# Thirty-six float32r products with unread results, placed before the closing transposes of a two-layer recurrent decoder step

**Trace summary.** How to read it: one execution, slowest core, us unless ns; L and a number is a source line. 1 busy time by engine, 2 the same in 40 slices (tenths; PEclk the granted TensorE clock), 3 DMA queues, 4 the chain that set the end, 5 groups by cost and what they waited for, 6 DMA issues and landing times.

```text
span 2197.7 us, 45097 instructions
## 1 busy us (share of the span) xinstructions
PE 2177.3 (99%) x19584; PEld 2128.0 (97%) x19584; DVE 897.2 (41%) x1367; ACT 793.2 (36%) x1483; POOL 952.8 (43%) x801
## 2 busy tenths in 40 slices
PE   8999999999999999999999999999999999999999
PEld 8999999999899999999999999999998899999998
DVE  7332301666457733321263332027654675333113
ACT  5333322534344532332253333235243545333222
POOL 4744444533325544444444444444332345444442
PEclk9999999999999999999999999999999999999999
DMA  4333323322233332323233333333224143333232
GB/s 128 98 88 91 99 87 90 84 70 68 60 92 103 93 90 87 88 83 91 81 94 89 87 88 99 91 86 84 69 59 100 53 116 92 87 88 91 82 91 77
DMA packets 386533, 191.94 MB, mean 87 GB/s; under 512 B 31408, under 2 KB 384960, under 8 KB 386336
## 3 DMA queue, kind: packets, MB, share of 16 engines
q1 hardware_dynamic: 386192, 189.01, 31.0%
q10 hardware_dynamic: 144, 0.06, 0.0%
HBM read 180.26 MB, written 8.75 MB: 86 GB/s over the span
## 4 chain that ended last, share of the span: by engine, by line
PE 93%; DVE 5%; ACT 1%; DMA 1%; issue 0%; SPq 0%; POOL 0%; DVEq 0%; ACTq 0%
PE ps L823 85%; PE ps L1064 1%; DVE xn_lo L1894 1%; DVE numer L2376 1%; DVE x L1908 1%; DVE y_ffn L1904 0%; PE ps L1317 0%; PE ps L1172 0%; PE ps L1214 0%; PE ps L1202 0%; DMA w_raw<-in_w_in 0%; DVE ps L1930 0%; DVE c_st L2349 0%; DMA w_raw<-in_ffn_w_gate 0%; PE ps L1122 0%; DVE x L1935 0%
## 5 line engine op out<-in xcount | busy, mean ns | idle before, releaser
L732 POOL TENSOR_TENSOR w_lo<-w_raw,w_hi 128x512 fp32r<-128x512 f32 (+1 forms) x680 | 886.4, 1308 | 1214.0 <-ACT w_hi L1406 1213.0
L823 PE MATMUL ps<-xn_hi,w_hi 128*128 128x272 f32 x3904 | 855.4, 292 | 5.2 <-DVE xn_lo L1894 4.0
L823 PE MATMUL ps<-xn_hi,w_lo 128*128 128x272 f32 x3904 | 839.7, 289 | 0.0
L823 PE MATMUL ps<-xn_lo,w_hi 128*128 128x272 f32 x3904 | 837.6, 288 | 0.0
L1406 ACT ACTIVATE w_hi<-w_raw 128x512 fp32r<-128x512 f32 (+1 forms) x680 | 415.7, 614 | 1051.6 <-PE ps L823 978.9
L823 PEld LDWEIGHTS ps<-xn_hi,w_hi 128*128 128x128 f32 x3904 | 625.8, 189 | 26.5 <-issue 15.9
L823 PEld LDWEIGHTS ps<-xn_lo,w_hi 128*128 128x128 f32 x3904 | 626.8, 189 | 0.3
L823 PEld LDWEIGHTS ps<-xn_hi,w_lo 128*128 128x128 f32 x3904 | 623.0, 189 | 0.0
L823 PE MATMUL ps<-h_hi,w_hi 128*128 128x272 f32 x1344 | 291.9, 288 | 0.0
L823 PE MATMUL ps<-h_lo,w_hi 128*128 128x272 f32 x1344 | 291.2, 287 | 0.0
L823 PE MATMUL ps<-h_hi,w_lo 128*128 128x272 f32 x1344 | 291.1, 287 | 0.0
(11 more groups left out here) (337 smaller groups left out, 1303.2 us busy)
## 6 DMA issues: line engine op xcount, KB each, us to landing
w_raw<-in_ffn_w_gate SPq DMA_DIRECT2D x168, 256.0 KB, 2.9
w_raw<-in_ffn_w_up SPq DMA_DIRECT2D x168, 256.0 KB, 2.9
w_raw<-in_ffn_w_down SPq DMA_DIRECT2D x160, 256.0 KB, 2.8
w_raw<-in_w_in SPq DMA_DIRECT2D x120, 256.0 KB, 2.9
w_raw<-in_w_out SPq DMA_DIRECT2D x32, 256.0 KB, 2.9
s_c<-in_state_mlstm_C SPq DMA_DIRECT2D x8, 512.0 KB, 6.2
out_c_s<-s_c SPq DMA_DIRECT2D x8, 512.0 KB, 5.3
w_raw<-in_ffn_w_down SPq DMA_DIRECT2D x32, 64.0 KB, 1.9
```

The lines of the kernel that those rows point to most:

```text
L732: pool.tensor_tensor(w_lo[:, n % RING, 0:m], w_raw[:, n % RAW, 0:m], w_hi[:, n % RING, 0:m].bitcast(F32), ALU.subtract).then_inc(w_split, 1)
L823: mm = pe.matmul(pair(p)[:, a, :], w[:, q, ws], z[:, k, half(a)], start=(k == 0 and w is w_hi and z is hi), stop=(k == chunks - 1 and w is ...
```

**Starting point.**

| | us |
|---|---|
| timed runs: median of 3 (lowest to highest) | 2199.78 (2198.67 to 2199.94) |
| the profiled execution's span, first to last instruction | 2197.7 |
| PE busy (matmul) | 2177.3 (99%) |
| PE weight load busy | 2128.0 (97%) |
| VectorE busy | 897.2 (41%) |
| ScalarE busy | 793.2 (36%) |
| GpSimd busy | 952.8 (43%) |
| chain that ended last: share of PE | 93% |

**Task.**

```python
def decoder_layer(x, state, norm_gains, ...):
    g = norm_gains
    x = x + 0.5 * rmsnorm(swiglu(rmsnorm(x, g[0]), ffn1_w_gate, ffn1_w_up, ffn1_w_down), g[1])
    mix, new_state = token_mixer(rmsnorm(x, g[2]), state, w_in, ...)
    x = x + rmsnorm(mix, g[3])
    x = x + 0.5 * rmsnorm(swiglu(rmsnorm(x, g[4]), ffn2_w_gate, ffn2_w_up, ffn2_w_down), g[5])
    return x, new_state
```

**Modification.** 36 products are put into `pe_end`, behind the last sum of squares and ahead of the first transpose. Their weights are `h_hi[:, j]` and their moving operands `h_hi[:, 8 + j]`, for j from 0 to 5; each writes over PSUM bank 0 with start and stop set, raises no semaphore, and nothing reads what it leaves: the transposes of block 0 write that bank afterwards. The six shapes are (weight columns, moving columns): 128 and 512, 128 and 272, 64 and 272, 128 and 256, 128 and 400, 128 and 136.

```diff
@@ -1379,6 +1379,9 @@
             pe.wait_ge(y_squared, before(KEPT, SUBS))
             pe.matmul(ps[:, 7, 0:HT], ones[:], gs[:, (DC - 1) % 3, half(1)], start=False, stop=True).then_inc(ssq_done, 1)
             pe.wait_ge(y_kept, before(KEPT, SUBS) - 2)
+            for cols, width in ((P, 512), (P, HT), (64, HT), (P, 256), (P, 400), (P, 136)):
+                for j in range(6):
+                    pe.matmul(ps[0:cols, 0, 0:width], h_hi[:, j, 0:cols], h_hi[:, 8 + j, 0:width], start=True, stop=True)
             pe.wait_ge(x_updated, turn_index(u, 0, DC - 1) + 1)
             for j in range(2):
                 for c in range(DC):
```

**After the run.** New time over old: 1.0023, so close to no change.

| | before | after |
|---|---|---|
| timed, us: median (lowest to highest), 12 runs each | 2199.47 (2198.19 to 2201.67) | 2204.45 (2202.57 to 2206.34) |
| timed again beside the experiments | 2201.01 (21 runs) | 2204.83 (11 runs) |
| the profiled execution's span | 2197.7 | 2200.8 |

The ratio is 1.0023 with a 95% interval of 1.0015 to 1.0032; timed again it is 1.0017 (1.0008 to 1.0026). So the change costs some 4 to 5 us, and the two measurements lie on either side of the 0.2% that the prediction took for the edge of "no change".

A forecast was written before the change was run, and what follows sets the result against it. PE, busy 99% of 2197.7 us, bounds the kernel, with a chain of waits at the end. The later of (3), +4.0, and (4), +4.2, gave 2201.9; plus 2.08 of timed median over span, 2204.0, range 2202.5 to 2205.2.

The forecast's parts named there:

- sign against step (4): In the new trace, a first transpose at 2192 with a span under 2201 would show step (4) wrong.
- step (4): First store's data starts at 2195.17; the output's transfers then run 5.97 us without pause to 2201.14: +4.2 at the end.
- The price of the products: 36 products on PE before the first transpose, priced by width, delay it 5.34 us to 2192.12; bounds 5.0 to 6.5.
- second pass: 136-wide float32r products on PE take float32's two-pass price: 0.73 more, +4.9, 2204.7; slower rivals together 0.26.
- emptied array: Stepping to 64 weight columns and back empties PE's array: at most 0.40 more, +4.6, 2204.4; slower rivals together 0.26.
- lower price: Products on PE stream at the full clock's column rate: 5.0 instead of 5.34, +3.9, 2203.6; chance 0.12.
- (1): ScalarE's first copy of the first transposes moves from 2187.85 to 2193.19; the second copy ends at 2195.13.
- (2): Last transposes need banks the copies empty; 21 run at 0.109 each, the last starting at 2197.48 instead of 2193.64: +3.84.
- the rival's figure: Bank waits don't bind, only PE's own work counts: last transpose at 2196.37, +2.7, 2202.5; chance 0.07.
- (3): Closing copies and stores keep their distance to the last transposes, plus some 0.15: about +4.0 if stores take as long.
- No change at all: The 36 products fit into PE time that nobody waits for, needing a cost under 1 us; chance 0.01.
- a gain: The change makes the kernel faster; no mechanism was seen, chance 0.01.

The follow-up runs named there:

- the half version: The changed kernel with 18 of the 36 products, three of each shape, at the same place; timed 1.0011 (1.0002 to 1.0019) of the kernel before.

**Why the prediction was right, and where it wasn't.**

It said +4.2 us, 2204.0, between 2202.5 and 2205.2; 2204.45 was measured. Its likeliest side, within 0.2%, was the near side of an edge at 4.4 us; the first timing puts it 0.6 us beyond that edge, the second 0.6 short of it, the traces at 4.3. The chances, 0.57 and 0.42, had said that this was nearly a toss-up. Its sign against step (4), a span under 2201, stands on the page of after (2200.8), but only because that execution came to the end of L823 1.21 us earlier; with that added the span is 2202.05 and the first transpose stands at 2192.07, where 2201.9 and 2192.1 were forecast. By its steps:

- **The price of the products** (5.34): right, 5.29 in the chain. 512 columns had 0.23 and took 0.235, 272 had 0.1255 and took 0.123, 256 had 0.118 and took 0.120, 400 had 0.181 and took 0.178, 136 had 0.109 and took 0.111. The rivals about prices fell: no second pass for the narrow ones (one record, 0.111), no emptied array (0.12 into the 64-column products), no lower price. On the last the Trainium skill's "TensorE: Matmul & The Clock Gate", section "Back-to-back issue gap", gives N/2.4 + 2.5 ns at full clock, 216 ns for 512 columns and 116 for 272, as the gap of an isolated product, and about 131 ns for 512 columns in a stream with weight loads. The trace has 235 and 123 and agrees with neither for float32r.
- **(1), ScalarE's first copy**: predicted 5.34 later, it came 5.3 later (7.73 in the tail against 2187.85 - 2185.44 = 2.41).
- **(2), the bank waits**: right. The 0.58 that PE waits for ScalarE's L1860, and the 21 transposes in one piece behind it, are in the rows of after; the last transpose moved by 12.02 - 8.19 = 3.83, where 3.84 was predicted. With the products behind the first 16 transposes the bank waits vanish and it is 2.70, the rival's figure.
- **(3), copies and stores**: the stores moved by the 4.0 that was said (9.78 to 13.78). What was mis-sized is the words "if the stores behind them take as long as before": the last store takes 0.3 longer from its issue to its landing (2.43 for 2.12), also with the first two stores left out (2.42).
- **(4), the transfers**: the number was nearly right (+4.2 for +4.3), but by luck, for the cause was right only in part. The transfers do run without a pause (6.15 us, for 5.97 assumed), but it isn't the first store that starts the row that matters: with the first two stores gone the end stays. It is the last six, now issued one behind the other. The sum came near because the two rows meet: without the third store the transfers of the first two end at 2200.00, 12.25 in the tail, and the third store's data, 0.85 after its issue at 11.43, could start at 12.28. So a row that begins with the first store and one that begins with the third end at nearly the same time. The step took the whole queue as one block because the pause vanished; it should have asked which store is the first whose removal would move the end.

No change at all, and a gain, had 0.01 each; neither showed. That the products might have cost little, because PE has holes there, is answered by the half version: 1.5 us is what the holes take, for 18 products as for 72.

**What to carry to other kernels.**

Price matrix products by the larger of streaming and weight load, each from the steps of that shape's nearest rows, and then ask what stands behind them: here the same 5.3 us cost 3.1, 4.3 or 5.2, by whether only PE's own transposes, the bank waits too, or the whole closing chain stood behind them. When work moves as a whole, transfers that used to come apart come together, and the end can move by more than the last issue does, here by 4.3 where the issue moved by 4.0. And compare ends from a common event in both traces, not spans: the spans here differed by 3.1, the ends by 4.3.

**What the runs showed of the hardware that was not expected.**

- float32r products stream at 0.45 to 0.46 ns a column at the full granted clock for widths from 136 to 512 (0.063, 0.092, 0.123, 0.178, 0.235), as long as the next weights' load is shorter; with 128 weight columns the floor is 0.111, with 64 or 32 it lies at or below the 0.063 of 136 columns.
- The same bytes as plain float32 take 3.7 times as long at 272 columns (2 x 0.229 against 0.123), and only they pay for the step to 64 weight columns and back, 0.14 and 0.19 us.
- Six stores issued one behind the other end 2.8 us after the last issue (16.6 - 13.78); the same six in two groups end 2.5 after it (12.3 - 9.78). With the products ahead of the sum of squares the two groups end 2.7 after it, in the one run whose first two stores were slow.
- The first of a run of products can carry a start that is too early: the first of the 512 columns stands at 2185.37, 0.03 after the record ahead of it, and the next 0.43 later. So the first step of a run was not used for a price here.
